# Hymba decoder step: decode rows of the down projection in fp32 on four column strips, with the first operands split earlier and bank pairs that rotate

## The edit

The decode rows leave the last group, which has two tiles now, and the meta rows are no longer computed in this stage. In each step of the second group four fp32 products (32 columns of `gT` against 256 columns of raw `w_down` each) write the four 32-row strips of one bank. VectorE puts the strips beside one another with four copies before it adds the residual. The first two loads are issued at the end of the up projection, and the first split is made in its last chunk; step 0 waits for the last products of the up projection tile by tile. The bank pairs rotate between groups. The transposes of `newT` are spread over six steps and use one bank. In the last group the last two steps are taken tile by tile, and the last tile is summed in two halves. Raw `w_down` buffers of the second group are released by TensorE instead of VectorE. The buffers move, and the gains of the second norm get their own tiles.

```diff
+            for m in range(2):
+                load_d(sp, m)
...
+                    act.wait_ge(f_split, 2 * FC)
+                    step_high(act, 0)
...
+                    step_low(dve, 0)
...
-        H_GROUPS = ((1, 2, 3), (4, 5, 6), (7, 8, 0))
+        H_GROUPS = ((1, 2, 3), (4, 5, 6), (7, 8))
+        PAIRS = ((3, 0, 1), (2, 3, 0), (1, 2))
+        DEC_BANK, TURN_BANK = 2, 3
         RAW, SPL = 4, 3
-        d_raw = [at(f"d_raw{i}", [P, D], E0 + 4096 * i) for i in range(RAW)]
-        d_hi = [at(f"d_hi{i}", [P, D], E0 + 127936 + 8192 * i, F32R) for i in range(SPL)]
-        d_lo = [at(f"d_lo{i}", [P, D], E0 + 132032 + 8192 * i, F32R) for i in range(SPL)]
-        g_hi = [at(f"g_hi{i}", [P, 3 * P], E0 + 16384 + 3072 * i, F32R) for i in range(SPL)]
-        g_lo = [at(f"g_lo{i}", [P, 3 * P], E0 + 17920 + 3072 * i, F32R) for i in range(SPL)]
+        d_raw = [at(f"d_raw{i}", [P, D], o) for i, o in enumerate((6400, 10496, E0 + 8192, E0 + 12288))]
+        d_hi = [at(f"d_hi{i}", [P, D], o, F32R) for i, o in enumerate((E0, E0 + 127936, E0 + 136128))]
+        d_lo = [at(f"d_lo{i}", [P, D], o, F32R) for i, o in enumerate((E0 + 4096, E0 + 132032, E0 + 140224))]
...
+        def load_d(sp, m):
+            k = h_steps[m][1]
+            sp.dma_start(d_raw[m % RAW][:, :], ins["w_down"][P * k:P * k + P, :]).then_inc(d_loaded[m % RAW], 16)
+        def step_cols(g):
+            return col0(H_GROUPS[g][0]), P * len(H_GROUPS[g])
+        def step_high(act, m):
+            g, k = h_steps[m]
+            act.wait_ge(d_loaded[m % RAW], 16 * (m // RAW + 1))
+            c, n = step_cols(g)
+            nc.scalar.activation(g_hi[m % SPL][:, 0:n], gT[:, k, c:c + n], ACT.Copy)
+            nc.scalar.activation(d_hi[m % SPL][:, :], d_raw[m % RAW][:, :], ACT.Copy).then_inc(d_high, 1)
+        def step_low(dve, m):
+            g, k = h_steps[m]
+            dve.wait_ge(d_high, m + 1)
+            c, n = step_cols(g)
+            nc.vector.tensor_tensor(g_lo[m % SPL][:, 0:n], gT[:, k, c:c + n], g_hi[m % SPL][:, 0:n].bitcast(F32), sub)
+            nc.vector.tensor_tensor(d_lo[m % SPL][:, :], d_raw[m % RAW][:, :], d_hi[m % SPL][:, :].bitcast(F32),
+                                    sub).then_inc(d_split, 1)
...
+            sp.wait_ge(f_used, 2 * FC - 1)
+            load_d(sp, 2)
+            load_d(sp, 3)
             sp.wait_ge(f_used, 2 * FC)
-            for t, name in ((lng, "ln2_g"), (lnb, "ln2_b")):
+            for t, name in ((ln2g, "ln2_g"), (ln2b, "ln2_b")):
                 sp.dma_start(t[:, :], ins[name].rearrange("(a d) -> a d", a=1).broadcast_to((P, D))).then_inc(gain_loaded, 16)
-            for m, (g, k) in enumerate(h_steps):
-                if m >= RAW:
+            for m in range(RAW, NK):
+                if h_steps[m - RAW][0] == 1:
+                    sp.wait_ge(d_used, m - RAW + 1)
+                else:
                     sp.wait_ge(d_split, m - RAW + 1)
-                sp.dma_start(d_raw[m % RAW][:, :], ins["w_down"][P * k:P * k + P, :]).then_inc(d_loaded[m % RAW], 16)
-                if k in (4, 6, 8):
-                    j = 3 * g + (k - 4) // 2
+                load_d(sp, m)
...
-            act.wait_ge(g_done, FC)
-            act.wait_ge(new_kept, FC)
-            for m, (g, k) in enumerate(h_steps):
+            act.wait_ge(f_used, 2 * FC)
+            for m in range(1, NK):
+                g, k = h_steps[m]
                 if m >= SPL:
                     act.wait_ge(d_used, m - SPL + 1)
-                act.wait_ge(d_loaded[m % RAW], 16 * (m // RAW + 1))
-                for c, o, n in cols_of(g):
-                    nc.scalar.activation(g_hi[m % SPL][:, o:o + n], gT[:, k, c:c + n], ACT.Copy)
-                nc.scalar.activation(d_hi[m % SPL][:, :], d_raw[m % RAW][:, :], ACT.Copy).then_inc(d_high, 1)
+                if g == 0:
+                    act.wait_ge(g_done, k + 1)
                 if m == FC:
-                    for j in range(6):
-                        if j:
-                            act.wait_ge(new_turned, j + 1)
-                        else:
-                            act.wait_ge(new_turned, 1)
-                        n = min(4, FC - 4 * j) * P
-                        nc.scalar.activation(new_rows[:, 512 * j:512 * j + n], ps[0:18, 6 + j % 2, 0:n], ACT.Copy).then_inc(new_out, 1)
+                    act.wait_ge(new_kept, FC)
+                step_high(act, m)
+                j = m - FC - SPL
+                if 0 <= j < 6:
+                    act.wait_ge(new_turned, j + 1)
+                    n = min(4, FC - 4 * j) * P
+                    nc.scalar.activation(new_rows[:, 512 * j:512 * j + n], ps[0:18, TURN_BANK, 0:n], ACT.Copy).then_inc(new_out, 1)
...
+            def tile_sum(j, bank, c0=0, n=D):
+                x = y[j % 6][:, c0:c0 + n]
+                return nc.vector.scalar_tensor_tensor(out=x, in0=x, scalar=ALPHA,
+                                                      in1=ps[:, bank:bank + 2, :].rearrange("p b c -> p (b c)")[:, c0:c0 + n],
+                                                      op0=mult, op1=add)
+            def decode_sum(j):
+                for q in range(4):
+                    last = nc.vector.tensor_copy(yd[:, 256 * q:256 * q + 256], ps[NS * q:NS * q + NS, DEC_BANK, 0:256])
+                dve_settle(last)
+                x = y[j % 6][0:NS, :]
+                return nc.vector.scalar_tensor_tensor(out=x, in0=x, scalar=ALPHA, in1=yd[:, :], op0=mult, op1=add)
...
+            def group_sums(g):
+                tiles = ([] if g != 1 else [None]) + list(PAIRS[g])
+                for t, pair in enumerate(tiles):
+                    j = FIRST_SUM[g] + t
+                    if t == len(tiles) - 1:
+                        dve.wait_ge(d_used, FC * (g + 1))
+                    else:
+                        dve.wait_ge(tile_done, (0, 2)[g] + t + 1)
+                    load_wait(j)
+                    last = decode_sum(j) if pair is None else tile_sum(j, 2 * pair)
+                    last.then_inc(y_summed, 1)
...
+            for m in range(1, NK):
+                g, k = h_steps[m]
+                step_low(dve, m)
+                if not g:
+                    continue
+                n = FIRST_SUM[g] - FIRST_SUM[g - 1]
+                if k == 1:
+                    group_sums(g - 1)
+                    dve.wait_ge(gain_loaded, 96)
+                if 2 <= k < 2 + n:
+                    tile_stats(FIRST_SUM[g - 1] + k - 2)
+                if 3 <= k < 3 + n:
+                    tile_norm(FIRST_SUM[g - 1] + k - 3)
+            dve.wait_ge(tile_done, 6)
+            load_wait(7)
+            tile_sum(7, 2 * PAIRS[2][0]).then_inc(y_summed, 1)
+            tile_stats(7)
+            tile_norm(7)
+            load_wait(8)
+            x = y[8 % 6]
+            st = stat[:, 128:140].rearrange("p (a s) -> p a s", a=2)
+            for h in range(2):
+                dve.wait_ge(tile_done, 7 + h)
+                dve_settle(tile_sum(8, 2 * PAIRS[2][1], 512 * h, 512))
+                last = nc.vector.bn_stats(st[:, h, :], x[:, 512 * h:512 * h + 512])
+            dve_settle(last)
+            nc.vector.bn_aggr(stat[:, 140:142], stat[:, 128:140]).then_inc(stats_done, 1)
+            tile_norm(8)
...
+        def pe_h(pe):
+            def tile(m, t):
+                g, k = h_steps[m]
+                b = 2 * PAIRS[g][t]
+                for h in range(2):
+                    last = mm3(ps[:, b + h, :], [x[m % SPL][:, P * t:P * t + P] for x in (g_hi, g_lo)],
+                               [x[m % SPL][:, 512 * h:512 * h + 512] for x in (d_hi, d_lo)], k == 0, k == FC - 1)
+                    if m == NK - 1 and t == 1 and h == 0:
+                        last.then_inc(tile_done, 1)
+                return last
+            def decode(m):
+                k = h_steps[m][1]
+                for q in range(4):
+                    last = nc.tensor.matmul(ps[NS * q:NS * q + NS, DEC_BANK, 0:256], gT[:, k, 0:NS],
+                                            d_raw[m % RAW][:, 256 * q:256 * q + 256], start=k == 0, stop=k == FC - 1)
+                return last
             for m, (g, k) in enumerate(h_steps):
-                dve.wait_ge(d_high, m + 1)
-                for c, o, n in cols_of(g):
-                    nc.vector.tensor_tensor(g_lo[m % SPL][:, o:o + n], gT[:, k, c:c + n],
-                                            g_hi[m % SPL][:, o:o + n].bitcast(F32), sub)
-                nc.vector.tensor_tensor(d_lo[m % SPL][:, :], d_raw[m % RAW][:, :], d_hi[m % SPL][:, :].bitcast(F32),
-                                        sub).then_inc(d_split, 1)
-                if g and k == 0:
-                    dve.wait_ge(d_used, m)
-                    for t in range(3):
-                        tile_sum(3 * (g - 1) + t)
-                if g and 1 <= k <= 3:
-                    tile_stats(3 * (g - 1) + k - 1)
-                if g and 2 <= k <= 4:
-                    tile_norm(3 * (g - 1) + k - 2)
-            for j in range(6, 9):
```

(151 more changed lines are left out.)

20 lines of the change are left out of this document (5 added, 15 removed).

## What the kernel has to compute

```python
def conv_ffn(h, conv_prev, w_ffn_in, conv_w, conv_b, w_down):
    T = h.shape[1]
    a, up = jnp.split(h @ w_ffn_in, [D_FF], axis=-1)
    ext = jnp.concatenate([conv_prev.astype(a.dtype), a], axis=1)
    conv = conv_b + sum(conv_w[j] * ext[:, j:j + T] for j in range(CONV_W))
    return (jax.nn.silu(conv) * up) @ w_down, ext[:, T:]

...
    ffn, conv_prompt = conv_ffn(h1, jnp.zeros((BATCH, CONV_W - 1, D_FF), h1.dtype), *ffn_w)
    h = layer_norm(DN_ALPHA * h1 + ffn, ln2_g, ln2_b)
y_prompt = h[:, N_META:]
...
    ffn, conv_sample = conv_ffn(h1, conv_sample, *ffn_w)
    hs = layer_norm(DN_ALPHA * h1 + ffn, ln2_g, ln2_b)
y_sample = hs
```

## The kernel as it stood

| what | value |
|---|---|
| median of three runs | 1738.73 us |
| the profiled execution | 1736.63 us |
| its span | 1734.8 us |
| TensorE busy | 1600.9 us (92%) |
| VectorE busy | 727.6 us (42%) |
| ScalarE busy | 569.1 us (33%) |
| GpSimd busy | 209.0 us (12%) |
| products `ps<-d_*,g_*` (three lines) | 158.8 + 157.8 + 157.6 us, 396 each |
| loads `d_raw<-in_w_down` | 66 of 512 KB, 3.5 us to landing |

### One profiled run, no edit

How to read it: one execution, slowest core, us unless ns; L and a number is a source line. 1 busy time by engine, 2 the same in 40 slices (tenths; PEclk the granted TensorE clock), 3 DMA queues, 4 the chain that set the end, 5 groups by cost and what they waited for, 6 DMA issues and landing times.

```text
span 1734.8 us, 26359 instructions
## 1 busy us (share of the span) xinstructions
PE 1600.9 (92%) x10609; PEld 1368.3 (79%) x10609; DVE 727.6 (42%) x1305; ACT 569.1 (33%) x1123; POOL 209.0 (12%) x313
## 2 busy tenths in 40 slices
PE   4999998898999998979979999999999979989994
PEld 4989996565666655558879999999999968768783
DVE  7424105655555444446622323322322324364644
ACT  2246214533565434331122222222222223243330
POOL 2100001103400374302100000000000000010101
PEclk9999998898999999989989999999999989999997
DMA  7212112011100575522221111111111034353530
GB/s 248 74 49 78 30 45 77 5 49 47 35 1 2 201 231 195 195 97 85 82 78 49 36 48 48 36 48 48 46 39 48 24 147 144 109 187 122 178 118 27
DMA packets 91170, 147.74 MB, mean 85 GB/s; under 512 B 6346, under 2 KB 63048, under 8 KB 91048
## 3 DMA queue, kind: packets, MB, share of 16 engines
q1 hardware_dynamic: 75242, 92.84, 16.9%
q0 software_dynamic: 15408, 52.30, 8.9%
q10 hardware_dynamic: 432, 1.37, 0.3%
HBM read 130.76 MB, written 15.72 MB: 84 GB/s over the span
## 4 chain that ended last, share of the span: by engine, by line
PE 66%; DVE 5%; issue 2%; ACT 2%; DMA 1%; POOL 0%; SPq 0%; DVEq 0%; ACTq 0%; POOLq 0%
PE ps L208 17%; PE ps L210 16%; PE ps L209 16%; PE ps L1252 4%; PE ps L1593 3%; PE ps L1572 2%; PE ps L1289 2%; PE ps L1619 2%; PE ps L1266 2%; DVE sst_m L1735 1%; DVE d_lo L2235 1%; DVE y L306 1%; DVE y L308 1%; DVE wo_lo L1854 0%; ACT pastT L1669 0%
## 5 line engine op out<-in xcount | busy, mean ns | idle before, releaser
L210 PE MATMUL ps<-h1T_hi,f_lo 128*128 128x358 f32 (+1 forms) x1056 | 344.3, 326 | 0.0
L209 PE MATMUL ps<-h1T_lo,f_hi 128*128 128x358 f32 (+1 forms) x1056 | 344.2, 326 | 0.0
L208 PE MATMUL ps<-h1T_hi,f_hi 128*128 128x358 f32 (+1 forms) x1056 | 343.2, 325 | 0.0
L210 PEld LDWEIGHTS ps<-h1T_hi,f_lo 128*128 128x128 f32 x1056 | 199.3, 189 | 0.0
L208 PEld LDWEIGHTS ps<-h1T_hi,f_hi 128*128 128x128 f32 x1056 | 199.2, 189 | 0.0
L209 PEld LDWEIGHTS ps<-h1T_lo,f_hi 128*128 128x128 f32 x1056 | 198.9, 188 | 0.0
L208 PE MATMUL ps<-d_hi,g_hi 128*128 128x512 f32 x396 | 158.8, 401 | 19.3 <-DVE d_lo L2235 16.5
L209 PE MATMUL ps<-d_lo,g_hi 128*128 128x512 f32 x396 | 157.8, 398 | 0.0
L210 PE MATMUL ps<-d_hi,g_lo 128*128 128x512 f32 x396 | 157.6, 398 | 0.0
L208 PE MATMUL ps<-w_hi,hT_hi 128*128 128x256 f32 (+2 forms) x504 | 141.4, 281 | 0.0
L209 PE MATMUL ps<-w_lo,hT_hi 128*128 128x256 f32 (+2 forms) x504 | 140.9, 279 | 0.0
(11 more groups left out here) (299 smaller groups left out, 2702.2 us busy)
## 6 DMA issues: line engine op xcount, KB each, us to landing
d_raw<-in_w_down SPq DMA_DIRECT2D x66, 512.0 KB, 3.5
f_raw<-in_w_ffn_in SPq DMA_DIRECT2D x88, 256.0 KB, 3.2
w_raw<-in_w_in SPq DMA_DIRECT2D x6, 1024.0 KB, 5.3
xs<-in_x_prompt SPq DMA_DIRECT2D x8, 512.0 KB, 4.2
h_res<-xs POOLq DMA_DIRECT2D x8, 512.0 KB, 3.0
wo_raw<-in_w_o SPq DMA_DIRECT2D x2, 2048.0 KB, 8.7
hr<-h_res SPq DMA_DIRECT2D x8, 512.0 KB, 3.5
h_res<-hr POOLq DMA_DIRECT2D x8, 512.0 KB, 3.0
```

The costliest lines, as they stand in the source:

```text
L208: nc.tensor.matmul(out, ah, bh, start=start, stop=False)
L209: nc.tensor.matmul(out, ah, bl, start=False, stop=False)
L210: return nc.tensor.matmul(out, al, bh, start=False, stop=stop)
```

## Forecast, written ahead of the run

TensorE was taken to set the end of the down projection. The terms 11 + 23 + 6 - 9 + 4 gave 35 us, taken as 37, so 1738.7 - 37 = 1702 us, range 1692 to 1715.

## On the chip

Change in run time: -1.7%.

The changed kernel takes 1707.7 us (median of eight runs, 1706.3 to 1708.62); the kernel before takes 1737.64 us in the eight runs beside it. The ratio is 0.9828, 95% interval 0.9817 to 0.9839: 30 us less. I had forecast 1702 us, within 1692 to 1715.

What follows compares the result with a forecast made beforehand.

Steps and rivals of the forecast that it cites:

- The start: Start of the down projection: about 10 us of TensorE idle time and about 1 us of half-clock loss go, 11 us.
- The decode rows: Last group: 132 short-tile products (31 us) give way to 88 fp32 products (8 us with changes of form), net 23 us.
- The strips overlap: Decode products: 88 fp32 products on four strips at 0.06 us each take 5 to 6 us.
- The first group change: Group changes: rotating pairs take away the wait for sums and transposes are spread, about 6 us saved.
- The second group change: Behind it VectorE needs 5.7 us a step against 2.8: about 7 us given back, the decode sum 2 us more.
- The tail: End of the down projection: 16 us of sums and norms become about 12, with one tile less and half sums, 4 us.
- The last step of my sum, 35 rounded up to 37: Total gain: 37 us taken instead of 35, as the stall may be smaller with splits up to three steps ahead.
- The slower outcome: Down projection: strips in turn cost 33 us and idle last-group steps hold TensorE at half clock, 1745 us; slower 0.02.

## Looking back

### Why the prediction held, and which of its terms were off

**The cause of the gain.** The kernel got 30 us faster because TensorE, which sets the end of the down projection, has less to do and fewer stops there. The profiled executions differ by 28.3 us. Of that, 13.1 us come from the start of the stage (TensorE no longer waits for its first operands), 14.1 from the decode rows, 9.4 from the change from the first to the second group and 2.5 from the tail; 8.4 are given back at the change to the last group and 2.4 lie ahead of the stage, in unchanged code. I had forecast 37 us and the sum of my terms was 35; the direction and the mechanisms were right, and two terms were badly sized. By these profiles the stage itself gained 30.7 us. The decode rows brought 9 us too little, while the start brought 2 and the first group change 3 more than forecast, so that the total looks better than its largest term: errors that partly cancel are luck.

**The start: right, 2 us low.** I took about 10 us of idle time and 1 us of half clock off. TensorE stood idle 10.6 us while the first 512 KB of weights came in and were split; now it stands idle not at all, and the first 396 products take 92.4 us instead of 94.8, since the granted clock stays at 1.00 (2.4 GHz) where it was 0.50 (1.2 GHz) for about 5 us behind the gap. That is 13.1 us. With loads, first split and the wait for the whole gated product put back, the kernel took 1717.5 us instead of 1707.7 and the gap of 10.4 us was there again.

**The decode rows: the term that was mis-sized most.** I forecast 31 us less for the third tile of the last group and 8 us for 88 fp32 products, net 23. The first half holds (132 x 0.2335 = 30.8). The second is about 16.7 us: a step of the second group takes 4.96 us, of which eighteen fp32r products are 4.20. The step that failed was the price of one product. I took it from a row of an earlier stage with the same form, "x32" in 2.0 us, and read 32 products: the trace writes two records for an fp32 product, and the source has only 16 products in that stretch. A count held against the loops of the source shows this before any run. With every decode product issued twice, four products cost 0.44 us, and the other 0.32 us of the 0.76 is the change from fp32r products to fp32 products on strips and back, once a step, which I had put at about 0.1 (whether the number format or the strips cost it, no run shows). Net gain 14 us, not 23.

**The strips overlap: right.** With the four products on one strip of 32 rows the kernel took 1731.2 us instead of 1707.7, and the four took 1.85 us up to the next product instead of 0.57. Less the 0.13 us that the change of form takes there (0.57 - 0.44), that is 1.72 against 0.44 us, a factor of 3.9. The Trainium skill, "TensorEngine Tiling (Array Packing)", Theoretical Speedup, gives up to four for a dimension of at most 32, and these runs agree. The Trainium skill, "TensorE: Matmul & The Clock Gate", Why this matters for your kernels, gives 2.38 for three such tiles with 512 columns; no run here has three tiles.

**The first group change: right in kind, low in size.** I took 6 us off for rotating pairs and spread transposes; it was 9.4 (103.6 - 92.5 = 11.1 us of loss before, 1.7 after, decode not counted; about that much is the time of the transposes themselves, 0.35 us for each four). Most of it is the transposes: in one place they kept ScalarE from splitting the next steps (it waited 13.2 us), TensorE then idled 3.8 us and restarted at half clock. Spreading them alone, in the kernel before, took its second group from 103.6 to 96.4 us and the kernel from 1736.0 to 1730.2. The wait for sums, which the rotation removes, was 1.4 us.

**The second group change: right.** I forecast that VectorE would need 5.7 us a step against TensorE's 2.8 and give back about 9 us, 2 of them for the decode sum. A step of VectorE took 5.4 us. The last group loses 12.1 us on the pure product time (7.8 us of idle time, most of the rest products at half clock) where it lost 3.7, so 8.4 us are given back. The wait for the decode sum was 1.2 us of it. With statistics and norms every fourth step, the kernel took 1697.0 us instead of 1707.7, TensorE was busy throughout but for the 1.2 us at the change, and the clock was 1.00 again. So dropping the third tile made the steps too short for what VectorE was asked to do in them, and of the 14 us from the decode rows only 14.1 - 8.4 = 6 reached the end.

**The tail: 2.5 us, not 4.** I let the products end at about 1707.1, where the last chain leaves TensorE; the last one ended at 1709.93. The chain of sums and norms that I had priced went from 16.1 to 12.9 us, 3.2 less, with one tile fewer; 0.7 us went back behind it, as the last store is now 512 KB (2.6 us to landing) and was 128 KB (1.9 us). The first tile finished early and the sums in halves brought nothing: with the plain order of steps and whole sums the kernel took 1707.0 us. In the changed order VectorE does the first tile's norm before the second tile's sum, also waiting about 1 us for GpSimd, and that uses up the head start of 2.8 us.

**The last step of my sum, 35 rounded up to 37** on the ground that splits made ahead would soften the stall, had no row behind it and the trace does not bear it out: 8.4 us were given back, close to the 9 of the sum.

**The slower outcome** that I named, 1745 us, needed the strips to follow one another and the last group to stay at half clock. Strips in turn were real as a price (28 us more in the stage than on four strips) but even so the kernel took 1731.2 us; half clock was granted for about 6 of the last group's 74 us.

### What to carry to other kernels

Before a price is read from a count in a trace, hold the count against the loops of the source: an operation may be more than one record. When a change takes products out of a step, add up what the other engines do in that step and compare it with the new length; work that may be done at any time (norms, copies, transposes) belongs in steps that have room, and here spacing it out was worth 11 us in one place and 6 in the other. A reordered last chain has to be followed on the engine that ends it, here VectorE, and not on the one that feeds it.

### What the runs showed of the hardware

- Fp32 products of 256 columns on four strips overlap almost fully: 0.44 us for four, 1.7 us on one strip.
- Going from fp32r products on the whole array to fp32 products on strips and back costs 0.32 us each time, beside the products.
- The trace writes two records for an fp32 product: eight for the four of a step, sixteen when each was issued twice.
- A stop of TensorE can cost more than its length. Behind 10.6 us of idle time the granted clock was 0.50 for about 5 us. Behind five stops of 0.8 to 2.3 us within 30 us it was 0.50 in two stretches of about 3 us; with four of the stops gone it was 1.00, and the kernel was 10.7 us faster for 6.6 us of idle time. The kernel before had stops of 1.40, 1.04 and 0.58 us in its last group and kept 1.00.
